# Spreading the gate rows of a gated DeltaNet layer over the partitions: fp32 products against single-pass products of a high and a low row

### Which function is being tuned?

```python
    g = -jnp.exp(A_log.astype(f32)) * jax.nn.softplus(a.astype(f32) + dt_bias.astype(f32))
    beta = jax.nn.sigmoid(bb.astype(f32))
...
    gcum = jnp.cumsum(gc, axis=-1)
    diff = gcum[..., :, None] - gcum[..., None, :]
    decay = jnp.exp(jnp.where(causal, diff, -jnp.inf))
    kb = kc * bc[..., None]
    A = jnp.where(strict, jnp.einsum('bnhik,bnhjk->bnhij', kb, kc) * decay, 0.0)
```

### What was edited?

The cumulated decays and the betas are kept in one block of twelve partitions, `gates_b`. VectorE rounds it to fp32r into partitions 0 to 11 of `gate_rows`, and writes the difference between the block and its rounded copy, rounded too, to partitions 32 to 43. A selector `row_pick` has the identity twice, at partitions 0 and 32, so one product over 44 partitions adds the high and the low row. All 36 spreading products become such single-pass products of fp32r operands. GpSimd clears the 64 rows once at the start. The two transposes per chunk become one. The block's betas are now finished before the scan, which overwrites the first six partitions.

```diff
+        gate_rows = place_r("gate_rows", NT, base=grow0)
+        row_pick = place_r("row_pick", 2 * H, base=pick0)
+        KG = 32 + 2 * H
...
+            step(pool.memset(gate_rows[0:64, :].bitcast(F32), 0.0))
+            pool.sem_inc(sig("consts"), 1)
...
             step(dve.tensor_scalar(gate_g, gate_g, gpar[0:H, 2:3], -1.0, ALU.mult, ALU.mult))
+            dve.wait_ge(sig("beta_exp"), 1)
+            step(dve.tensor_scalar(gates_b[0:2 * H, :], gates_b[0:2 * H, :], 1.0, None, ALU.add))
+            step(dve.reciprocal(gates_b[0:2 * H, :], gates_b[0:2 * H, :]))
             for n in range(TT):
-                dve.tensor_tensor_scan(gc[0:H, n * P:(n + 1) * P], ones[0:H, :], gate_g[:, n * P:(n + 1) * P], 0.0, ALU.mult, ALU.add)
-            step(dve.tensor_copy(gc[0:H, SEQ:], gate_g[:, SEQ:]))
-            dve.wait_ge(sig("beta_exp"), 1)
-            step(dve.tensor_scalar(beta[0:2 * H, :], beta[0:2 * H, :], 1.0, None, ALU.add))
-            step(dve.reciprocal(beta[0:2 * H, :], beta[0:2 * H, :]))
+                dve.tensor_tensor_scan(gates_b[0:H, n * P:(n + 1) * P], ones[0:H, :], gate_g[:, n * P:(n + 1) * P], 0.0, ALU.mult, ALU.add)
+            step(dve.tensor_copy(gates_b[0:H, SEQ:], gate_g[:, SEQ:]))
+            dve.wait_ge(sig("consts"), 2)
+            step(dve.tensor_copy(gate_rows[0:2 * H, :], gates_b[0:2 * H, :]))
+            dve.tensor_copy(row_pick[0:32, :], ident[0:32, 0:2 * H])
+            dve.tensor_copy(row_pick[32:64, :], ident[32:64, 32:32 + 2 * H])
+            step(tt_(gate_rows[32:KG, :], gates_b[0:2 * H, :], gate_rows[0:2 * H, :].bitcast(F32), ALU.subtract))
             dve.sem_inc(sig("gates_ready"), 1)
...
-                free(dve.tensor_copy(tok_b, src[:, 2 * H:3 * H]), "gcol", n)
+                free(dve.tensor_copy(tok_b, src[:, H:2 * H]), "gcol", n)
...
-            for i, v in enumerate((gc, beta)):
-                for h in range(H):
-                    n = H * (i + 1)
-                    ins = mm(o[:, (i * H + h) * NS:(i * H + h + 1) * NS], ident[0:n, i * H + h:i * H + h + 1].to_broadcast([n, P]), v[0:n, SEQ:NT], True, True)
+            for h in range(2 * H):
+                ins = mm(o[:, h * NS:(h + 1) * NS], row_pick[0:KG, h:h + 1].to_broadcast([KG, P]), gate_rows[0:KG, SEQ:NT], True, True)
             full(ins, "sgate")
...
-                for name, v, r0_, n_rows in (("gb", gc, 0, H), ("bb", beta, H, 2 * H)):
+                for name, r0_ in (("gb", 0), ("bb", H)):
...
-                            ins = mm(o[:, q * P:(q + 1) * P], ident[0:n_rows, h:h + 1].to_broadcast([n_rows, P]), v[0:n_rows, chunk], True, True)
+                            ins = mm(o[:, q * P:(q + 1) * P], row_pick[0:KG, h:h + 1].to_broadcast([KG, P]), gate_rows[0:KG, chunk], True, True)
...
-                tr(o[:, 0:H], gc[0:H, chunk], H)
-                full(tr(o[:, H:3 * H], beta[0:2 * H, chunk], 2 * H), "gcol", n)
+                full(tr(o[:, 0:2 * H], gates_b[0:2 * H, chunk], 2 * H), "gcol", n)
```

More of the change, by code:

```diff
@@ L375, in hybrid_step @@
         stage_mask = place(7, P)
+        grow0 = at[0]
+        at[0] += NT
+        pick0 = at[0]
+        at[0] += 16
         pcol1 = place(85)
@@ L380, in hybrid_step @@
         ln_col = pcol2.rearrange("p (w l k) -> p w l k", w=4, l=DEPTH)
-        gc = place(NT)
-        beta = place(NT)
+        gates_b = place(NT)
         gpar = place(4)
@@ L959, in _ @@
             act.activation(gpar[0:H, 2:3], gpar[0:H, 0:1], ACT.Exp).then_inc(sig("gate_log"), 1)
-            act.activation(beta[0:2 * H, :], beta[0:2 * H, :], ACT.Exp, scale=-1.0).then_inc(sig("beta_exp"), 1)
+            act.activation(gates_b[0:2 * H, :], gates_b[0:2 * H, :], ACT.Exp, scale=-1.0).then_inc(sig("beta_exp"), 1)
             act.activation(gate_l, gate_e, ACT.Ln, bias=1.0).then_inc(sig("gate_log"), 1)
@@ L1287, in _ @@
             src = take(dve, "projx", 0, "ab")
-            dve.tensor_copy(beta[0:2 * H, :], src[0:2 * H, 0:NT])
+            dve.tensor_copy(gates_b[0:2 * H, :], src[0:2 * H, 0:NT])
             step(dve.tensor_scalar(gate_a, src[0:H, 0:NT], gpar[0:H, 1:2], None, ALU.add))
```

### What does the profiler show before the change?

One profiled execution on the slowest core, in us unless ns is written; L12 is line 12 of the kernel. 1 busy time (PEld: TensorE's weight loads), 2 busy tenths in 40 slices (PEclk: granted clock), 3 DMA queues, 4 the chain that ended last, 5 costly groups with the idle time before them and its releaser, 6 DMA issues.

```text
span 1797.2 us, 23424 instructions
## 1 busy us (share of the span) xinstructions
PE 1712.4 (95%) x8848; PEld 1431.3 (80%) x8849; DVE 1243.5 (69%) x1163; ACT 952.7 (53%) x833; POOL 108.7 (6%) x115
## 2 busy tenths in 40 slices
PE   7999899989999999979999999999999999999995
PEld 4688778779999967847888888888888888888873
DVE  2347446355665530447888888888888888888897
ACT  0334011233333232227777777777777777777763
POOL 3100252000000000000000000000000000000200
PEclk8999688989999999889999999999999999999998
DMA  6624102168887362248999999999999999999990
GB/s 222 223 94 143 47 1 71 56 234 296 291 292 224 118 208 94 87 178 312 393 373 373 388 354 394 372 371 393 371 372 389 354 394 374 367 393 358 386 393 31
DMA packets 217428, 484.51 MB, mean 270 GB/s; under 512 B 7606, under 2 KB 38475, under 8 KB 217315
## 3 DMA queue, kind: packets, MB, share of 16 engines
q1 hardware_dynamic: 205648, 439.99, 67.4%
q0 software_dynamic: 10880, 41.36, 6.7%
q10 hardware_dynamic: 830, 2.21, 0.3%
HBM read 452.43 MB, written 31.24 MB: 269 GB/s over the span
## 4 chain that ended last, share of the span: by engine, by line
PE 89%; DVE 6%; issue 2%; ACT 2%; DMA 0%; DVEq 0%; ACTq 0%; SPq 0%
PE ps L1889 86%; PE ps L1886 3%; DVE split_w L1255 2%; DVE sb L1255 1%; ACT split_w L1136 1%; DVE sb L1795 0%; ACT sb L1183 0%; DMA sb<-in_x_sample 0%; ACT sb L1200 0%; DVE sb L1861 0%; DVE sb L1869 0%; DVE sb L1870 0%; DVE sb L1579 0%; DVE sb L1786 0%; ACT sb L1045 0%
## 5 line engine op out<-in xcount | busy, mean ns | idle before, releaser
L1255 DVE TENSOR_TENSOR split_w<-half_slots,split_w 128x2048 fp32r<-128x2048 f32 x330 | 753.1, 2290 | 182.1 <-ACT split_w L1136 103.0
L1889 PE MATMUL ps<-split_w,split_xe 128*128 128x512 f32 x2688 | 636.9, 393 | 7.4 <-DVE split_w L1255 6.8
L1136 ACT ACTIVATE split_w<-half_slots 128x2048 fp32r<-128x2048 f32 x288 | 551.3, 1919 | 166.3 <-PE ps L1889 166.0
L1889 PEld LDWEIGHTS ps<-split_w,split_xe 128*128 128x128 f32 x2688 | 499.4, 188 | 115.0 <-DVE split_w L1255 11.6
L1889 PE MATMUL ps<-sb 128*128 128x264 f32 (+10 forms) x2192 | 469.5, 376 | 30.8 <-issue 7.4
L1889 PEld LDWEIGHTS ps<-sb 128*128 128x128 f32 (+5 forms) x2192 | 364.3, 206 | 127.4 <-issue 63.6
L1889 PE MATMUL ps<-split_w,split_he 128*128 128x512 f32 x1344 | 314.9, 390 | 3.0 <-DVE split_he L1255 3.0
L1889 PEld LDWEIGHTS ps<-split_w,split_he 128*128 128x128 f32 x1344 | 251.7, 188 | 55.8 <-DVE split_he L1255 4.1
L1889 PE MATMUL ps<-x_hi,split_w 128*128 128x264 f32 x896 | 164.8, 286 | 6.1 <-DVE x_lo L1255 6.1
L1889 PEld LDWEIGHTS ps<-x_hi,split_w 128*128 128x128 f32 x896 | 140.2, 191 | 6.4 <-issue 6.4
L1255 DVE TENSOR_TENSOR sb<-sb,ps 128x384 f32<-128x384 f32 (+2 forms) x178 | 97.1, 563 | 48.7 <-PE ps L1889 44.4
(11 more groups left out here) (222 smaller groups left out, 626.8 us busy)
## 6 DMA issues: line engine op xcount, KB each, us to landing
half_slots<-in_moe_w_gu SPq DMA_DIRECT2D x184, 1024.0 KB, 7.0
half_slots<-in_moe_w_down SPq DMA_DIRECT2D x104, 1024.0 KB, 7.5
late_half<-in_moe_w_gu SPq DMA_DIRECT2D x40, 1024.0 KB, 7.2
half_slots<-in_ffn_w_gu SPq DMA_DIRECT2D x28, 1024.0 KB, 6.4
half_slots<-in_ffn_w_down SPq DMA_DIRECT2D x14, 1024.0 KB, 6.1
sb<-in_a_w_in SPq DMA_DIRECT2D x6, 2048.0 KB, 8.2
sb<-in_w_out SPq DMA_DIRECT2D x4, 2048.0 KB, 8.4
x_sent_rows<-sb POOLq DMA_DIRECT2D x4, 2048.0 KB, 11.4
```

The lines of the kernel that those rows point to most:

```text
L1136: act.activation(split_w[:, off % SPLITS, 0, :], halves[half], ACT.Copy).then_inc(sig("unit_hi"), 1)
L1255: return dve.tensor_tensor(o, x0, x1, op)
L1889: return pe.matmul(o, l, r, start=start, stop=stop)
```

### How long did it take before?

| what | value |
| --- | --- |
| time, median of 3 (lowest, highest) | 1798.97 us (1798.65, 1801.48) |
| span of the profiled execution (its own time as profiled; no separate device time is given for it) | 1797.2 us |
| TensorE busy, share of the span | 1712.4 us, 95% |
| VectorE, ScalarE, GpSimd busy | 1243.5, 952.7, 108.7 us |
| chain that ended last, by engine | PE 89%, DVE 6%, issue 2%, ACT 2% |
| mean granted TensorE clock | 0.963 |
| DMA, mean over the span | 270 GB/s |

### What did the forecast say?

TensorE's instruction stream was taken as the bound: halving 72 gate records saves 2.4 to 3.6 us for samples and 1.5 to 2.1 us per chunk, transposes 0.2, together 5.5 to 8. Taking 5.5 gave 1793.5 us, range 1789 to 1797.5.

### Did it help?

The edit saved 0.57% of the run time.

The changed kernel took 1787.97 us (median of 10 runs, 1783.63 to 1795.11) beside 1797.7 us for the kernel before on the same chip (10 runs, 1793.84 to 1803.33). The ratio over all runs is 0.9943, 95% interval 0.9932 to 0.9954, so 10.2 us less (8.3 to 12.2); the medians lie 9.7 us apart. The profiled execution took 1785.58 us, its span is 1783.8 us.

The account below looks back on a forecast made before the run.

Parts of the forecast that it names:

- The sum of 5.5 us: Whole kernel: shorter gate products and omitted transposes save 5.5 to 8 us together; 5.5 us was taken.
- The samples' gates: Samples' spreading products on TensorE: twelve fewer records save 2.4 us, up to 3.6 us if single-pass records are also shorter.
- twelve records of 128 columns: Each chunk's gates at full clock: twelve single-pass records take 0.8 to 1.5 us instead of 2.94, saving 1.5 to 2.1 us.
- the low end of 5.5 to 8 us: Whole kernel: 5.5 us taken from the summed saving, because part of the second chunk's gain may wait.
- banks that ScalarE empties: Second chunk's gates: part of their gain may wait for these banks, so 5.5 us of 5.5 to 8 was taken.
- the dense and expert stages: Stages behind the gates: they start earlier by what is saved; nothing in them changes.
- a way to lose: TensorE's clock rises later or falls again in the inverse's steps: some 8 us longer products, 1802 us; slower 0.07.
- the range that began at 1789 us: Whole kernel: predicted time 1793.5 us, range 1789 to 1797.5 us; faster by over 0.2% with chance 0.68.
- The loss that the forecast named: First chunk's gates run just after the clock rose from 0.53 to 1.00; shorter work might make it rise later.
- VectorE's added copies and subtraction: VectorE: about 1.3 us of added work falls before waits of 1.25 and 4.34 us for ScalarE, off the chain.
- The transposes left out: Chunks' gates on TensorE: omitting these transposes gives 0.2 us.

### Why the prediction had the right mechanism and too small a gain

**The main cause.** The change made the kernel 10.2 us faster because it takes 36 of 72 records of the products that spread the gates off TensorE's chain, the path of work that ends last: 5.5 us by their own durations, and the other 4.7 us by a higher granted clock in the stages behind. A record is one pass of a product, an fp32 product has two, and a record costs about the same in either form: 24 single-pass records of 128 columns took 2.89 us when each product was issued twice, 24 fp32 records 2.94 us in the kernel before. With the records doubled again, all else as changed, the kernel took 1797.54 us beside 1799.16 us, ratio 0.9986 (0.9972 to 0.9999). So about three quarters of the 10.2 us (by that interval, half to nearly all) go and come with those records. Single-pass products for the samples alone gave 3.8 us, for the chunks alone 5.9 us, together 9.7 us.

**The sum of 5.5 us was right as a sum of durations.** The samples' gates gave 2.44 us on the chain (24.33 to 21.89 us), where 2.4 to 3.6 us was forecast. For a chunk of 128 prompt tokens, twelve single-pass products took 1.55 us at full clock where 24 fp32 records took 2.94 us, so 1.4 us for each chunk. The forecast was 1.5 to 2.1 us, because it let twelve records of 128 columns take 0.8 to 1.5 us by their columns. On the chain the second chunk gave 1.72 us, with the transpose that it lost. With each place at the clock that it had in the kernel before, these are 2.44 + 1.39 + 1.72 = 5.55 us. That this meets the 5.5 us taken, the low end of 5.5 to 8 us, is in part luck: the low end was taken because part of the second chunk's gain might wait for banks that ScalarE empties, and there the twelve products ran with no idle time before them (1.55 us). The records were dearer than forecast instead.

**The step that failed: no term for a higher clock behind the gates.** The forecast let the dense and expert stages start earlier with nothing in them changed, put at nothing what the clock might give in any stage behind the gates, and counted it only as a way to lose. For the dense stage (274.31 and 273.33 us) and the experts (995.5 and 995.8 us) that held. The time came out at 1787.97 us, just below the range that began at 1789 us, because the stages between ran at a higher clock. In the profiles the steps of the first inverse went from 40.28 to 38.65 us with the same 216 records (clock 0.87 to 0.91), output projection and first norm from 61.59 to 58.37 us (0.87 to 0.91), the second layer's mixer from 146.40 to 142.70 us (0.93 to 0.95). That is 1.6 + 3.2 + 3.7 = 8.5 us in one pair of profiles, whose spans lie 13.4 us apart, more than the medians. A smaller part of the miss is the starting point: the forecast counted from 1798.97 us, the median of three runs, and ten runs gave 1797.7 us.

The loss that the forecast named came true as well in this pair, and was small: the first chunk's gates met the clock at 0.50 (1.2 GHz) instead of 1.00 (2.4 GHz) and gave nothing instead of 1.4 us, and the work right behind them took 16.92 us instead of 16.47 us at 0.62 instead of 0.79.

**How much of the gain is the clock.** 10.2 - 5.5 leaves 4.7 us. Run by run the time follows the clock: over the timed runs of nine sets, each kernel for itself, 0.001 more mean clock goes with 1.2 us less. The mean clock was 0.9678 in the 10 runs of the kernel after and 0.9632 in 54 runs of the kernel before (taken on another occasion). Taking the 36 records out of the span, some of which ran at the low clock, would by itself take the mean to 0.9638, by the durations and clocks in the trace of the kernel before; the other 0.0040 is worth 4.8 us. So the size agrees.

**What stays open: why the clock was higher.** Take from each kernel's gain over the kernel before the time of the records that it lacks or has more; each figure here is uncertain by 2 to 3 us. Where the chunks' products are single-pass something is left: 4.7 us in the changed kernel, 5.9 - 0.6 = 5.3 us with 4.9 us of state products put back into it (5.5 - 4.9 leaves 0.6), 5.9 - 3.1 = 2.8 us with the samples' products left in fp32, and 2.5 us, barely clear of nothing, with every gate record doubled. Where they are fp32, little or nothing is: 3.8 - 2.4 = 1.4 us with only the samples' products changed, 4.7 - 4.9 = -0.2 us in the kernel before with a mixer 4.9 us shorter, and -2.5 + 2.0 = -0.5 us in the kernel before with 2.0 us more work. So a shorter mixer alone brought no clock gain, and neither of the single-pass halves alone brought all of it; that it goes with the chunks' single-pass products is what these runs suggest, not what they show.

The traces do not say by which path. In one stretch of 156 equal records, 500 us behind the change, the kernel before took 32.62 us at 0.84, the changed kernel 30.94 us at 0.89, and the one with doubled records 29.25 us at 0.94, reaching it only 0.14 us earlier in its span than the kernel before; the one with the shorter mixer and fp32 gates took 29.25 us too. Whether so small a shift decides, or the form of the products, or something else that no run here isolated, stays open.

**What held.** VectorE's added copies and subtraction, forecast at 1.3 us, took 1.0 us, filled a wait of 1.25 us and moved nothing. The transposes left out, forecast at 0.2 us, are inside the second chunk's 1.72 us; no run shows them by themselves.

### What carries over to other kernels?

Count the records of small TensorE products on the chain: here the cost of one hardly depended on its form, nor at the low clock on whether it had 8 or 128 columns, and halving their number saved 5.5 us in all. This saving of 0.3%, made ahead of stages bound by TensorE, came with a clock term of nearly its own size, 4.7 us; a range for such a change should reach that far to both sides. To know what was saved, compare stretches of the same records at the same granted clock, or do each part alone and the whole doubled. And before a higher mean clock is read as a gain, work out what taking work at the low clock out of the span does to the mean by itself: 4.9 us out at 0.53 would take it here from 0.9632 to 0.9644.

### What did the runs show of the hardware that was not expected?

Twelve single-pass records of 44 rows and 128 columns took 1.55 us at full clock, 0.129 us each, and 2.82 us at 0.50, 0.235 us each; 24 of them took 2.89 us at full clock, so the second twelve added 0.112 us each. An fp32 record of 6 or 12 rows cost 0.122 us and 0.228 us (24 in 2.94 and 5.48 us). Twelve single-pass products of 8 columns took 2.72 us, hardly less than twelve of 128 columns at the low clock. The Trainium skill, page "TensorE: Matmul & The Clock Gate", section "Back-to-back issue gap", gives about 81 ns for each product in a stream of weight loads and 128-column products; no stretch of single-pass gates here came near it.

Runs of one kernel spread by 10 us (1793.42 to 1803.66 us over 35 runs of the kernel before), and the granted clock goes with it: 0.968 in a run of 1793.48 us, 0.960 in the one of 1803.66 us. The same page of the Trainium skill, in "What's actually happening", says that the clock gate's timing does not restart with the kernel, so that the point at which the clock changes varies. The runs agree in that one kernel's mean clock went from 0.960 to 0.968, and the traces of different kernels in that an equal stretch met 0.84, 0.89 and 0.94.
